# Modulation of one channel tile at a time at the head of a two-block kernel, with products of ones ahead of it

### What does this kernel compute?

```python
def adaln_terms(cond, w_ada, b_ada):
    m = jax.nn.silu(cond) @ w_ada + b_ada          # w_ada: 1024 x 3072
    return jnp.split(m, 3, axis=-1)                # shift, scale, gate
...
shift_l, scale_l, gate_l = adaln_terms(c, ada_w[li], ada_b[li])
shift_c, scale_c, gate_c = adaln_terms(c_ctx, ada_w[li], ada_b[li])
xl = rms_norm(h_lat, norm_w[li]) * (1.0 + scale_l[:, None, :]) + shift_l[:, None, :]
xc = rms_norm(h_ctx, norm_w[li]) * (1.0 + scale_c) + shift_c
...
au_l, av_l, az_l, bq_l, bk_l, bv_l, bz_l = jnp.split(xl @ w_in, EVEN_SPLITS, axis=-1)
au_c, av_c, az_c, bq_c, bk_c, bv_c, bz_c = jnp.split(xc @ w_in, EVEN_SPLITS, axis=-1)
```

### Which lines change?

A quantum now holds the 128 shift columns and the 128 scale columns of one channel tile, loaded as two transfers for each half. The steps of the head go by one channel tile: one quantum, one tile's norm, half of a weight chunk split, twelve value products. All eight quanta use one bank (`sc[:, 1]`) and the fourth value bank is `ac`, not `tr[:, 1]`. Each quantum's sums wait for the bias of the quantum before. In the order of the loads each weight chunk comes between its two quanta, not behind them; the first later pair of quanta is loaded two chunks earlier. Ahead of everything, TensorE does 20 products of ones.

```diff
+N_WARM = 20
-ADA_QUANTUM = [4, 0, 5, 1, 6, 2, 7, 3] + list(range(ADA_FIRST, ADA_ALL))
+ADA_LOAD = {6: 0} | {s + 2: j for j, s in enumerate(ADA_SLOTS) if j}
...
-            return (bank(n) if name == "av" else (sc[:, 0, :], sc[:, 1, :], ac[:, :])[n]) if n < 3 else tr[:, 1, :]
+            av, bv = (bank(0), bank(1), bank(2), ac[:, :]), (sc[:, 0, :], sc[:, 1, :], ac[:, :], tr[:, 1, :])
+            return (av if name == "av" else bv)[n]
...
-            return (sc[:, 1, :], ac[:, :])[n % 2]
+            return sc[:, 1, 0:ADA_COLS]
...
+                    for e in range(2):
+                        c0 = D * e + P * n
+                        sp.dma_start(dst[:, :, P * e:P * e + P], src[:, :, c0:c0 + P]).then_inc(done, 16)
             for r in range(HELD):
                 load_ada(2 * r)
+                load_raw(r)
                 load_ada(2 * r + 1)
-                load_raw(r)
...
-                if r - 2 in ADA_OF_SLOT:
-                    for n in ada_pair(ADA_OF_SLOT[r - 2]):
+                if r in ADA_LOAD:
+                    for n in ada_pair(ADA_LOAD[r]):
...
+            head_split_hi(0)
+            modulated_hi(0)
+            head_split_hi(1)
             x_turned_to(4)
...
-            for pair in range(1, 4):
-                ada_evacuate(2 * pair)
-                ada_evacuate(2 * pair + 1)
-                split_hi(pair)
-                modulated_hi(pair, 0)
-                modulated_hi(pair, 1)
+            for k in range(1, KT):
+                ada_evacuate(k)
+                if k == 1:
+                    x_turned_to(5)
+                elif k == 2:
+                    x_turned_to(7)
+                modulated_hi(k)
+                if k + 1 < KT:
+                    head_split_hi(k + 1)
+                if k == 1:
+                    x_turned_to(6)
             nc.scalar.activation(small[:, 60:61], ones[:, 0:1], ACT.Gelu)
             split_hi(HELD)
...
+            for k in range(KT):
+                ada_finish(k)
+                dve.wait_ge(ada_set, k + 1)
+                modulation(0, k, k + 1, 2 * k + 2)
+                if k == 0:
+                    dve.wait_ge(rs_set, 1)
+                for half in range(2):
+                    norm_tmp(2 * k + half, k, (LAT, CTX)[half], amod[:, 0, half, k:k + 1], (LAT, CTX)[half])
+                if k == 0:
+                    head_split_lo(0)
+                for half in range(2):
+                    norm_lo(2 * k + half, k, (LAT, CTX)[half], mod[:, 0, k, half:half + 1])
+                if k + 1 < KT:
+                    head_split_lo(k + 1)
             split_lo(HELD)
...
-                if n >= 2:
-                    pe.wait_ge(ada_set, n - 1)
-                condition_sums(n, ada_bank(n)[:, 0:ADA_COLS]).then_inc(ada_summed, 1)
+                if n:
+                    pe.wait_ge(ada_set, n)
+                condition_sums(n, ada_bank()).then_inc(ada_summed, 1)
...
+            pe.wait_ge(ones_set, 1)
+            for _ in range(N_WARM):
+                nc.tensor.matmul(bank(0)[:, 0:P], ones[:], ones[:], start=True, stop=True)
             pe.wait_ge(ident_in, 16)
...
+            condition_turn(0)
             spread(0, 4)
-            condition_turn(0)
-            condition(1)
             turn_x(4)
-            condition_turn(1)
             turn_x(5)
-            turn_x(6)
-            condition(2)
-            turn_x(7)
...
+            for k in range(KT):
+                if k + 1 < KT:
+                    condition(k + 1)
+                value_part("av", k // 2, k % 2, (0, 1))
+                if k + 1 < KT:
+                    condition_turn(k + 1)
+                value_part("av", k // 2, k % 2, (2, 3))
+                if k < 2:
+                    turn_x(k + 6)
```

More of the change, by code:

```diff
@@ L547, in build_program @@
         hi_done, lo_done = sem("hi_done"), sem("lo_done")
+        first_hi, first_lo = sem("first_hi"), sem("first_lo")
         proj_done, half_done = sem("proj_done"), sem("half_done")
@@ L656, in build_program, with ada_landed, ada_bank @@
                        (V_KVN, t["c_kv_norm_w"]))
-        def ada_bank(n):
-            return (sc[:, 1, :], ac[:, :])[n % 2]
+        def ada_landed(n):
+            early = ADA_FIRST // NADA_RAW
+            return 32 * min(n // NADA_RAW + 1, early) + 16 * max(n // NADA_RAW + 1 - early, 0)
+        def ada_bank():
+            return sc[:, 1, 0:ADA_COLS]
         def sums_ready(n):
@@ L767, in load_ada @@
                     sp.wait_ge(*sums_ready(n - NADA_RAW))
-                q = ADA_QUANTUM[n]
-                c0 = ADA_COLS * (q % 12)
-                src = t["ada_w"][q // 12].rearrange("(k p) m -> p k m", p=P)[:, :, c0:c0 + ADA_COLS]
                 for half in range(2):
                     tiles = slice(4 * half, 4 * half + 4)
-                    sp.dma_start(ada_raw[:, n % NADA_RAW, tiles, :], src[:, tiles, :])\
-                        .then_inc(ada_in[half][n % NADA_RAW], 16)
+                    dst, done = ada_raw[:, n % NADA_RAW, tiles, :], ada_in[half][n % NADA_RAW]
+                    src = t["ada_w"][n // 12 if n >= ADA_FIRST else 0].rearrange("(k p) m -> p k m", p=P)[:, tiles, :]
+                    if n >= ADA_FIRST:
+                        c0 = ADA_COLS * (n % 12)
+                        sp.dma_start(dst, src[:, :, c0:c0 + ADA_COLS]).then_inc(done, 16)
+                        continue
+                    for e in range(2):
+                        c0 = D * e + P * n
+                        sp.dma_start(dst[:, :, P * e:P * e + P], src[:, :, c0:c0 + P]).then_inc(done, 16)
             for r in range(HELD):
                 load_ada(2 * r)
+                load_raw(r)
                 load_ada(2 * r + 1)
-                load_raw(r)
             for r in range(HELD, RB + LAYERS_2 * C2):
@@ L885, in ada_evacuate @@
                     act.wait_ge(ada_turned, n - 1)
-                nc.scalar.activation(ada_rows[:, n % 2, :], ada_bank(n)[:, 0:ADA_COLS], ACT.Copy).then_inc(ada_copied, 1)
+                nc.scalar.activation(ada_rows[:, n % 2, :], ada_bank(), ACT.Copy).then_inc(ada_copied, 1)
             def ada_pair_evacuate(j):
@@ L893, in ada_pair_evacuate, with modulated_hi, head_split_hi @@
                 nc.scalar.activation(tanh[:, 1, :], bank(g), ACT.Copy).then_inc(freed["act"], 1)
[L895 to L901, removed]
+            def modulated_hi(k):
+                act.wait_ge(amod_set, 2 * k + 2)
+                for half in range(2):
+                    norm_hi(2 * k + half, k, (LAT, CTX)[half], mod[:, 0, k, half:half + 1])
+            def head_split_hi(k):
+                r, e = k // 2, k % 2
+                act.wait_ge(landed[r % NRAW], 16 * (r // NRAW + 1))
+                if r >= NSPLIT:
+                    weights_used(act, r)
+                cols = slice(512 * e, 512 * e + 512)
+                nc.scalar.activation(split_slot(r)[0][:, cols], raw[:, r % NRAW, cols], ACT.Copy)\
+                    .then_inc(hi_done if e else first_hi, 1)
             for c0, src in vec_sources:
@@ L923, in _ @@
             x_turned_to(3)
-            ada_evacuate(1)
+            head_split_hi(0)
+            modulated_hi(0)
+            head_split_hi(1)
             x_turned_to(4)
[L926 to L931, removed]
-            for pair in range(1, 4):
-                ada_evacuate(2 * pair)
-                ada_evacuate(2 * pair + 1)
-                split_hi(pair)
-                modulated_hi(pair, 0)
-                modulated_hi(pair, 1)
+            for k in range(1, KT):
[9 more added lines that the diff above has]
+                    x_turned_to(6)
             nc.scalar.activation(small[:, 60:61], ones[:, 0:1], ACT.Gelu)
@@ L1067, in _ @@
             context_square(HALVED + 1)
-            act.wait_ge(amod_set, 10)
+            act.wait_ge(amod_set, 2 * KT + 2)
             def l1_norm_hi(v0, v1):
@@ L1466, in _, with ada_finish, ada_pair_finish, ada_terms @@
             nc.vector.tensor_scalar(cond32[:, :, 0:2], cond[:], 0.5, None, ALU.mult).then_inc(cond_set, 1)
-            def ada_finish(n):
-                q = ADA_QUANTUM[n]
-                layer, m0 = q // 12, 2 * (q % 12)
[L1472 to L1478, removed]
+            def ada_finish(k):
+                dve.wait_ge(ada_turned, k + 1)
+                ada_terms(ada_bank(), mod[:, 0, k:2 * KT:KT, :], vec[:, V_ADAB + k:V_ADAB + 2 * KT:KT]).then_inc(ada_set, 1)
+            def ada_pair_finish(j):
+                q = ada_pair(j)[0]
+                g = G1_OF[("adat", j)]
+                layer, m0 = q // 12, 2 * (q % 12)
+                col = V_ADAB + NADA * layer + m0
                 proj_ready(dve, g, None)
[L1480 to L1485, removed]
+                ada_terms(bank(g), mod[:, layer, m0:m0 + 4, :], vec[:, col:col + 4]).then_inc(freed["dve"], 1)
+            def ada_terms(turned, terms, bias):
+                n = terms.shape[1]
+                bias = bias.rearrange("p (e a) -> p e a", a=1).broadcast_to([P, n, 2])
```

(44 more changed lines are left out.)

### What does the profiler show before the change?

How to read it: one execution, slowest core, us unless ns; L and a number is a source line. 1 busy time by engine, 2 the same in 40 slices (tenths; PEclk the granted TensorE clock), 3 DMA queues, 4 the chain that set the end, 5 groups by cost and what they waited for, 6 DMA issues and landing times.

```text
span 1051.9 us, 17822 instructions
## 1 busy us (share of the span) xinstructions
PE 1031.1 (98%) x6745; PEld 880.1 (84%) x6745; DVE 734.1 (70%) x1569; ACT 592.4 (56%) x1188; POOL 2.6 (0%) x10
## 2 busy tenths in 40 slices
PE   5999999999999999999999999999999999999997
PEld 3677777788996779999898988889989898888886
DVE  4635477786687767798689775658797788665565
ACT  3534245553364556668667664445578767655444
POOL 0000000000000000000000000000000000000000
PEclk9999999999999999999999999999999999999999
DMA  9898661223342225565455556666465456555662
GB/s 324 268 341 258 187 212 42 79 63 100 85 116 80 72 62 142 145 181 141 134 147 160 152 166 188 194 184 181 138 162 161 129 146 166 156 168 178 185 216 82
DMA packets 203693, 165.39 MB, mean 157 GB/s; under 512 B 7116, under 2 KB 172728, under 8 KB 203608
## 3 DMA queue, kind: packets, MB, share of 16 engines
q1 hardware_dynamic: 203088, 163.28, 53.0%
q0 software_dynamic: 192, 0.66, 0.2%
q10 hardware_dynamic: 328, 0.32, 0.1%
HBM read 163.18 MB, written 1.05 MB: 156 GB/s over the span
## 4 chain that ended last, share of the span: by engine, by line
PE 90%; DVE 6%; ACT 2%; issue 1%; DMA 0%; ACTq 0%; DVEq 0%
PE pj L2093 24%; PE pj L2095 23%; PE pj L2094 23%; DVE w_lo L1346 2%; PE tr L2675 1%; PE pj L2188 1%; PE ac L2455 1%; PE tr L2321 1%; PE ac L2605 1%; PE sc L2441 1%; PE sc L2309 1%; PE ac L2335 1%; ACT w_hi L844 1%; PE sc L2444 1%; PE ac L2608 0%
## 5 line engine op out<-in xcount | busy, mean ns | idle before, releaser
L1346 DVE TENSOR_TENSOR w_lo<-raw,w_hi 128x1024 fp32r<-128x1024 f32 (+2 forms) x258 | 309.4, 1202 | 151.5 <-ACT w_hi L844 150.5
L844 ACT ACTIVATE w_hi<-raw 128x1024 fp32r<-128x1024 f32 (+2 forms) x258 | 267.6, 1040 | 97.0 <-PE pj L2095 89.8
L2093 PE MATMUL pj<-h_hi,w_hi 128*128 128x256 f32 (+1 forms) x960 | 296.8, 309 | 0.5 <-DVE m_lo L1752 0.2
L2095 PE MATMUL pj<-h_hi,w_lo 128*128 128x256 f32 (+1 forms) x960 | 290.5, 303 | 0.0
L2094 PE MATMUL pj<-h_lo,w_hi 128*128 128x256 f32 (+1 forms) x960 | 290.3, 302 | 0.0
L2093 PEld LDWEIGHTS pj<-h_hi,w_hi 128*128 128x128 f32 x960 | 183.2, 191 | 15.3 <-issue 7.4
L2095 PEld LDWEIGHTS pj<-h_hi,w_lo 128*128 128x128 f32 x960 | 183.1, 191 | 7.2
L2094 PEld LDWEIGHTS pj<-h_lo,w_hi 128*128 128x128 f32 x960 | 183.3, 191 | 6.4
L2093 PE MATMUL pj<-w_hi,h_hi 128*128 128x512 f32 x344 | 137.5, 400 | 0.5 <-DVE h_lo L1420 0.5
L2095 PE MATMUL pj<-w_hi,h_lo 128*128 128x512 f32 x344 | 134.2, 390 | 0.0
L2094 PE MATMUL pj<-w_lo,h_hi 128*128 128x512 f32 x344 | 134.2, 390 | 0.0
(11 more groups left out here) (386 smaller groups left out, 1487.4 us busy)
## 6 DMA issues: line engine op xcount, KB each, us to landing
raw<-in_w_in_dram SPq DMA_DIRECT2D x152, 512.0 KB, 3.8
ada_raw<-in_ada_w_dram SPq DMA_DIRECT2D x48, 512.0 KB, 8.4
raw<-in_even_w_in_dram SPq DMA_DIRECT2D x28, 512.0 KB, 6.6
raw<-in_w_branch_dram SPq DMA_DIRECT2D x24, 512.0 KB, 3.5
raw<-in_w_out_dram SPq DMA_DIRECT2D x16, 512.0 KB, 4.4
raw<-in_odd_w_in_dram SPq DMA_DIRECT2D x11, 512.0 KB, 3.9
raw<-in_even_w_out_dram SPq DMA_DIRECT2D x8, 512.0 KB, 3.9
raw<-in_odd_w_out_dram SPq DMA_DIRECT2D x8, 512.0 KB, 3.9
```

Source lines behind the costliest of these rows:

```text
L844: last = nc.scalar.activation(hi, src, ACT.Copy)
L1346: last = nc.vector.tensor_tensor(lo, src, hi.bitcast(F32), ALU.subtract)
L2093: nc.tensor.matmul(dst, lh, rh, start=first, stop=False)
L2095: return nc.tensor.matmul(dst, ll, rh, start=False, stop=final)
```

### How fast was the old version?

| what | value |
|---|---|
| time, median of 3 runs | 1053.96 us (1053.23 to 1054.45) |
| the profiled execution's own time | 1054.13 us |
| its span in the trace | 1051.9 us |
| TensorE matmul busy (PE) | 1031.1 us, 98% |
| VectorE busy (DVE) | 734.1 us, 70% |
| ScalarE busy (ACT) | 592.4 us, 56% |
| chain that ended last | PE 90%, DVE 6%, ACT 2%, issue 1% |
| transfers from 10 to 40 us | 343 to 358 GB/s |

### Did it help?

The edit hardly moved the run time (+0.12%).

The kernel after the change took 1055.12 us (median of 21 runs, 1054.27 to 1056.78), the kernel before 1053.96 us in as many runs beside it. The ratio is 1.0012, with a 95% interval of 1.0007 to 1.0018: slower, by a little over 1 us. The profiled execution took 1055.0 us, and its span is 1053.2 us.

What follows compares the result with a forecast made beforehand. TensorE's own work was taken to bind: second quantum at 18.1 us, then 29.4, 1.3, 0.8 and 2.8 to 52.4, a 1.0 wait to 53.4, less 1.1 to 52.3, against 53.16 before; hence 1053.2 us, range 1050.4 to 1055.2.

Steps and rivals of the forecast that it cites:

- the start of the value products: In the head: the first channel tile needs one quantum instead of two, so value products start near 19 us, not 22 to 25.
- TensorE's own work binds: Up to 40 us: TensorE has little idle time, 4.2 us for each channel tile, with transfers at about 350 GB/s.
- the second quantum could start at 17.0 us: In the head: second quantum at about 18.1 us with the clock as it was, 17.0 at best with products of ones.
- the strongest way to the other side: Shift and scale columns in 512-byte pieces: if a sixth slower, transfers grow by 4.5 us, ending near 1056.5 us.
- Seven steps of one channel tile and two turns of x: In the head after the second quantum starts: seven steps of 4.2 us make 29.4, two turns of x 1.3.
- The last tile's chain: At the end of the values: a chain that no quantum covers, 0.8 us, before its twelve products of 2.8.
- The wait for the next chunk's split: Behind the values: the split no longer hides, TensorE waits another 1.0 us, so the chunk starts at 53.4.
- The products of ones: At the start: may raise the clock early, saving about 1.1 us; nothing if it falls again waiting for x.
- a shift of the head: From 53 us on TensorE is full, so a shift of the head passes to the end.

### Why was the prediction wrong?

The forecast was 1053.2 us, 0.8 us faster, with the likeliest outcome within 0.2%. The kernel took 1055.12 us against 1053.96, a ratio of 1.0012: still within 0.2%, and by 0.1 us within the forecast's range, which ended at 1055.2, but on the other side. That it fell inside is luck; the forecast had the start of the value products and one wait wrong, by 1.9 us in sum.

The main cause of the outcome is the length of the pieces in which the modulation's weights are loaded. A quantum, the 1 MB of these weights that TensorE sums in one go, used to be 256 columns side by side, 1 KB for each row of the matrix; now it is 128 shift columns and 128 scale columns, 512 bytes each. From 10 to 40 us the transfers moved 309 GB/s instead of 353. TensorE was ready for the second half of the first quantum 0.87 us, and for that of the second 1.08 us, before the data was there. With pieces of 1 KB in the changed kernel (the same work on other columns) the rate was 352 GB/s, the first value product came at 17.13 us instead of 19.31, and the kernel took 1053.69 us, level with the kernel before (ratio 1.0001, 0.9992 to 1.0010). With pieces of 512 bytes alone put into the kernel before, the rate was 304 GB/s and the time 1057.05 us (ratio 1.0031, 1.0021 to 1.0041). Half as many transfers with the same pieces left the rate at 308 GB/s, so it is the length and not the number. The new order of the loads, with a weight chunk of 512 KB ahead of the second quantum, was not put back by itself; with the new order and pieces of 1 KB TensorE still waited 0.47 us for the second quantum, so the order may be a part of what is left.

The time has a second part. Of the 21 executions after the change, ten with a mean granted clock of 0.998 or more have a median of 1054.74 us, and the eleven below it 1056.22. Over all kernels with pieces of 512 bytes the mean was below 0.998 in 31 of 61 executions, and with pieces of 1 KB in 10 of 75. So some of the loss comes from a lower clock in more executions; it is so without products of ones too (10 of 19 against 4 of 53), and why the shorter pieces go with it is not shown. The cause above does not hang on it: in one group of runs, and with a mean clock of 0.998 or more, the changed kernel with pieces of 1 KB took 1053.46 us, and with pieces of 512 bytes 1055.16 (half as many transfers) and 1054.87 (no products of ones).

The transfers in 40 equal slices from 10 to 40 us, GB/s, in the kernel after, and then in the changed kernel with pieces of 1 KB:

```profile
GB/s 293 290 311 375 343 303 294 290 290 291 291 291 289 302 340 367 321 313 283 298 294 289 299 293 292 290 366 349 313 296 290 290 291 290 289 300 309 357 352 322
```

```profile
GB/s 351 352 377 373 359 344 350 350 350 344 350 366 388 352 366 348 350 348 348 350 350 362 386 358 362 347 345 347 348 350 351 369 378 362 354 354 345 323 298 293
```

With pieces of 512 bytes the quanta move at 290, with pieces of 1 KB at 350; the humps, 340 to 375 and 366 to 388, are by the order of the loads the weight chunks between them, whose pieces are 2 KB long. The Trainium skill's page "DMA: Bandwidth & Descriptors", section "Specifications", gives 512 B and more as the least transfer for line rate. By that rule the pieces of 512 bytes would have lost nothing; the runs here show 290 against 350 GB/s, and the measurement decides. The same section of the Trainium skill's page gives about 358 GB/s as the limit from memory for one core. The means of 352 and 353 GB/s with pieces of 1 KB lie just under it; single slices of 0.75 us go above it, up to 388.

Point by point:

- The forecast said that TensorE's own work binds before 40 us. That held in the main for the kernel before, where TensorE was busy for 28.55 of the 30 us from 10 to 40, and failed for the changed one, with 26.67. The step that failed is that the second quantum could start at 17.0 us and run through, with data at the old rate. Its first half started at 17.02, but its second half at 18.74. The first value product (the first product of the projection) came at 19.31, where the sum had 17.0 and a quantum of 1.1: 1.2 us late.
- The late data was named as the strongest way to the other side, with transfers a sixth slower, 4.5 us more for all of them, and a time of 1056.5 us. The rate did fall by a sixth inside the quanta. But I took the delay and its slack at the far end, where every later quantum was there in time; the time was lost at the first two, where there is no slack.
- Seven steps of one channel tile and two turns of x, from the first value product on, were put at 29.6 us and took 30.3. The pace was nearly right: 4.3 for 4.2 for a step, and 0.53 us for each turn where 1.3 was put for both. What is left is one wait of 0.69 us, a term that the forecast put at nothing: on ScalarE the copy of a turned tile of x stood ahead of a norm that was ready.
- The last tile's chain was put at a wait of 0.8 us; the gap between the products was 1.24 us, 49.59 to 50.83. The wait for the next chunk's split was put at 1.0 and was 0.66. These two terms, forecast from rows of the kernel before, came out at 1.9 for 1.8 in sum. With 1.2 and 0.7 from the points above that makes the 2.0 us by which the next chunk, at 54.34, missed the forecast's 52.3.
- The products of ones, done ahead of everything to raise the clock, were to save 1.1 us if it held. In the profiled execution it held: the first eight transposes of x took 1.06 us, where twelve take 2.95 without the products of ones. It saved nothing that could be measured: without these products the ratio was 1.0015 (1.0006 to 1.0024) against 1.0012, and the second quantum's data came at 18.28 there and at 18.74 with them.
- From 53 us on a shift of the head was to pass to the end unchanged. In the traces it did: 998.7 us from the next chunk to the end before, 998.9 after, with a shift of 1.18 us. That the medians differ by 1.16 us is in part chance, since the median lies between executions of two clocks.

The steps of one tile do have a cost of their own, and it is why pieces of 1 KB alone bring no gain. Three operations were moved in ScalarE's order: the copy of the turned tile of x behind the norm that was ready, the table load and the next chunk's high part to earlier places. From the first value product to the next chunk it then took 33.75 and 33.62 us in the two kernels with this order, and 35.02 to 35.40 in the four without. The kernel took 1054.38 us with short pieces and 1052.09 us with long ones, the latter 0.09% faster than the kernel before (0.9991, 0.9983 to 1.0000), at the edge of what the runs can tell from nothing. That is about the gain that was forecast, but no proof of the rest of its sum: with this order the wait for the next chunk's split, put at 1.0, is gone as well.

### What carries over to other kernels?

When a change regroups what is loaded, look at the length of each contiguous piece as well as at the bytes: here half the length cost a sixth of the rate while the pieces moved. Slack of a stream has to be looked for at its first consumer, where nothing has yet piled up, and not at its last. And when steps are made finer, list for each queue what stands ahead of the now shorter chain: a copy or a table load that hid behind two tiles' products shows behind one's.

### What did the runs show of the hardware that was not expected?

Products of ones ahead of a wait can leave the clock lower afterwards. The granted clock (the number before the last two of a row) of the changed kernel with half as many transfers, in four stretches of 1 us:

```profile
10.00:11.00 1.00, 1.00 (x8) 0.78 (x8) 1.00 (x2) 0.71 (x3) 0.00 (x0) 1.00 1.20 292
...
12.00:13.00 1.00, 0.45 (x3) 0.05 (x1) 0.81 (x6) 0.51 (x1) 0.00 (x0) 0.50 1.07 350
...
17.00:18.00 1.00, 1.00 (x7) 1.00 (x7) 0.51 (x4) 0.63 (x2) 0.00 (x0) 0.50 1.20 291
...
19.00:20.00 1.00, 1.00 (x19) 0.48 (x17) 1.00 (x4) 0.86 (x3) 0.00 (x0) 1.00 1.20 291
```

The granted clock fell to 0.50, 1.2 GHz, at about 11 us and was back at 2.4 GHz after 18. TensorE had been idle for 2.10 us between the products of ones and the first transpose. In the kernel with ScalarE's order moved and in the one with that and pieces of 1 KB, where it had been idle for 1.26 and 1.58 us, the clock fell as well; in the changed kernel and in the one with pieces of 1 KB, where it had been idle for 0.64 and 0.89 us, it stayed. The products of ones themselves also differed: they took 6.09 to 6.26 us in the three where the clock fell, and 7.28 and 7.36 in the two where it stayed. So five executions show an order, and which of the two it goes by is open; none was made to test it. Without the products of ones the first quantum ran at half pace as well (1.81 us), but the eight products that spread the norm's factors, soon behind it, took 1.06 us, against 1.74 in the execution above. The record of the granted clock does not tell this by itself: in the kernel before it reads 1.00 from 10 to 20 us, though sixteen products of a quantum took 1.94 us there and 1.07 later.

The granted clock also fell for a few us between 420 and 440 us in three of the eight profiled executions (0.83 from 430 to 440 us in the kernel without products of ones), where TensorE is nearly always busy. There the span behind the head was 1.4 us longer and more. Part of the spread of each kernel's times, some 2 us and more, probably comes from there; in the other executions only the mean clock of the whole launch was recorded, and in every kernel those with a mean below 0.998 have the longer median, by 0.5 to 1.9 us.
